# States of the samples layer by layer, weights after x, the final factor per token: an eight-core decoder trunk

## The diff under test

The samples' states are prepared for one layer at a time, in phase A of that layer's even step: the convolution's state in unit 1, the five pooling pieces in units 2 to 6. Before step 0 GpSimd waits for twelve of x's sixteen loads before it issues the first weight tile; all of x is transposed and both norms taken before the mods, whose tiles come as shift, scale, shift, scale; the first projection of each step waits for one chunk of h at a time. In the final norm ScalarE multiplies x by final_g, the sums of squares come out with tokens on partitions (four columns in place of 512), and the factor is applied when the transposed rows are copied out of PSUM; the second half's first tile and the samples move into wout of step 7. The last 15 rows of the pooling's input are copied from a result that is there, not projected again, and the matmul with the block before writes only the 16 columns that it can change.

The order of the norms and of the first tiles:

```diff
-PIECES = [(l, g, w, c0, nc) for l in range(L) for g, w in enumerate(POOL_WIN) for c0, nc in (((0, 64), (64, 64)) if w == 16 else ((0, 128),))]
+PIECES = [(g, w, c0, nc) for g, w in enumerate(POOL_WIN) for c0, nc in (((0, 64), (64, 64)) if w == 16 else ((0, 128),))]
...
+def state_no(l, i):
+    return 1 + 6 * l + (1 if l else 0) + i + 1
...
+RMS = [(i, ti) for i in range(NSTEP + 1) for ti in range(NT[i])] + [(9, 0), (9, 2), (9, 1)]
+RMS_NO = {k: x for x, k in enumerate(RMS)}
...
 def rms_no(i, ti):
-    return TB[i] + ti
...
-STREAM = [(0, "a", t) for t in range(4)]
+    return RMS_NO[i, ti]
...
+STREAM = [(0, "a", t) for t in (0, 2, 1, 3)]
```

TensorE:

```diff
                 for k in range(8):
                     x_group(0, k)
-                pe.wait_ge(at["cc",].free, 1)
-                mod(0, 0)
                 pe.wait_ge(v_const, 1)
-                rms(0, 0)
                 for k in range(8, 16):
                     x_group(0, k)
-                mod(0, 1)
+                rms(0, 0)
                 rms(0, 1)
-                mod(0, 2)
-                mod(0, 3)
...
+                pe.wait_ge(at["cc",].free, 1)
+                for t in (0, 2, 1, 3):
+                    mod(0, t)
...
+            def first_project(n, b, slot, blk_of_kc, ti):
+                c0, wd, _ = TILES[n][ti]
+                for kc in range(KC):
+                    pe.wait_ge(a_h, 16 * n + 8 * ti + kc + 1)
+                    ins = pe.matmul(b.ap[:, 0:wd], slot[:, blk_of_kc(kc) * 128:(blk_of_kc(kc) + 1) * 128], hT[:, kc, c0:c0 + wd], start=kc == 0, stop=kc == KC - 1)
                 return ins
...
-                    if m == 0:
-                        h_ready(n, ti)
                     for c in (3, 2, 1, 0):
                         b = begin(("A", n, m, ti, c))
-                        project(b, slot, lambda kc: kc * 4 + c, c0, wd).then_inc(b.full, 1)
+                        if m == 0 and c == 3:
+                            first_project(n, b, slot, lambda kc: kc * 4 + c, ti).then_inc(b.full, 1)
+                        else:
+                            project(b, slot, lambda kc: kc * 4 + c, c0, wd).then_inc(b.full, 1)
...
                     if n == 0:
                         x_group(1, 2 * u)
                         x_group(1, 2 * u + 1)
-                        if u < 4:
-                            pe.wait_ge(ld_st, 16 * (u + 2))
-                            transposes(("sconv", u), lambda p: [(p[:, q * NS:(q + 1) * NS], st32[0:NS, q * 128:(q + 1) * 128]) for q in range(8)], ident[0:NS, 0:NS])
+                    if sup == 0 and u == 1:
+                        pe.wait_ge(ld_st, 16 * state_no(l, 0))
+                        transposes(("sconv", l), lambda p: [(p[:, q * NS:(q + 1) * NS], st32[0:NS, q * 128:(q + 1) * 128]) for q in range(8)], ident[0:NS, 0:NS])
...
-                    if n == 0 and u in (2, 7):
-                        spool(u // 4)
+                    if sup == 0 and u == 0:
+                        spool(l)
                 if sup:
-                    rows_of(("poolp", n), slot, SUPTOK - 15, 15)
...
-                        ins = pe.matmul(o, prev, ptb[:, g * 4 + 1, :], start=False, stop=True)
+                        ins = pe.matmul(o[:, 0:16], prev, ptb[:, g * 4 + 1, 0:16], start=False, stop=True)
...
+            def rms_rows(i, ti):
+                b = begin(("rms", i, ti))
+                nt = min(128, TILES[i][ti][1])
+                for kc in range(KC):
+                    pe.wait_ge(a_sq, 8 * rms_no(i, ti) + kc + 1)
+                for blk in range(1 if ti == 2 else 4):
+                    for kc in range(KC):
+                        ins = pe.matmul(b.ap[0:nt, blk:blk + 1], sqs[kc][:, blk * 128:blk * 128 + nt], ones[:, 0:1], start=kc == 0, stop=kc == KC - 1)
+                ins.then_inc(b.full, 1)
...
-                pe.wait_ge(v_fin, 8 * (rms_no(8 + i, blk // 4) - TB[8]) + 8)
+                pe.wait_ge(a_fin, 8 * fin_no(8 + i, blk // 4) + 4 * half + 4)
...
                 for j in range(KC):
                     wo(n, j, 1)
-                    if n == 7 and j == 3:
-                        rms(9, 0)
+                    if n == 7 and j == 1:
+                        rms_rows(9, 0)
+                    if n == 7 and j == 4:
+                        rms_rows(9, 2)
+                    if n == 7 and 2 <= j < 6:
+                        y_group(1, 2 * j - 4)
+                        y_group(1, 2 * j - 3)
+                    if n == 7 and j == 6:
+                        for half in range(2):
+                            pe.wait_ge(a_fin, 8 * fin_no(9, 2) + 4 * half + 4)
+                            transposes(("YS", half), lambda p: [(p[0:NS, i * 128:(i + 1) * 128], xT[1][:, half * 4 + i, SUPTOK:NTS]) for i in range(4)], ident[:, :])
...
             def finish():
-                for k in range(8):
+                for k in (8, 10, 12, 14):
                     y_group(1, k)
-                rms(9, 1)
-                rms(9, 2)
-                for k in range(8, 16):
+                rms_rows(9, 1)
+                for k in (9, 11, 13, 15):
                     y_group(1, k)
```

ScalarE:

```diff
+            def final_g(i, ti, chunks):
+                c0, wd, _ = TILES[i][ti]
+                for kc in chunks:
+                    act.wait_ge(a_sq, 8 * rms_no(i, ti) + kc + 1)
+                    act.activation(out=xT[i % 2][:, kc, c0:c0 + wd], in_=xT[i % 2][:, kc, c0:c0 + wd], func=AF.Copy, scale=col(O_FG + kc)).then_inc(a_fin, 1)
...
+                    if sup and k == 7:
+                        o, c = OUT["poolp", n]
+                        act.wait_ge(st_out[o], 16 * (c - 1))
+                        act.activation(out=cxb[:, k, :], in_=b.ap[:, :], func=AF.Copy)
+                        act.activation(out=outb[o][96:128, :], in_=b.ap[96:128, :], func=AF.Copy).then_inc(b.free, 1)
...
+                act.wait_ge(v_fin, fin_no(8 + i, blk // 4) + 1)
...
+                act.activation(out=dst, in_=b.ap[:, :], func=AF.Copy, scale=fin[:, blk % 4, 1 + blk // 4:2 + blk // 4]).then_inc(b.free, 1)
...
             def wout(n):
                 if n < 7:
                     h_add(n + 1, 0, range(4, 8))
                     h_add(n + 1, 1, range(KC))
-                else:
-                    for blk in range(4, 8):
-                        y_half(0, blk)
-                    squares(9, 0, range(KC))
+                    return
+                for j in range(KC):
+                    if j % 2:
+                        y_half(0, 4 + j // 2)
+                    squares(9, 0, (j,))
+                    final_g(9, 0, (j,))
+                squares(9, 2, range(KC))
+                final_g(9, 2, range(KC))
+                for j in range(KC):
+                    squares(9, 1, (j,))
+                    final_g(9, 1, (j,))
+                    if 3 <= j < 7:
+                        y_half(1, j - 3)
```

VectorE:

```diff
-                dve.wait_ge(ld_cols, 16)
-                mod(0, 0)
-                rms(0, 0)
                 for blk in range(4, 8):
                     x_half(0, blk)
-                mod(0, 1)
+                rms(0, 0)
                 rms(0, 1)
-                mod(0, 2)
-                mod(0, 3)
-                dve.wait_ge(v_mod, 2)
                 x_ready(0, 0)
-                h_scale(0, 0, range(KC))
                 x_ready(0, 1)
+                dve.wait_ge(ld_cols, 16)
+                for i in range(2):
+                    mod(0, i)
+                    mod(0, 2 + i)
+                    dve.wait_ge(v_mod, 2 * i + 2)
+                    h_scale(0, 0, range(4 * i, 4 * i + 4))
                 h_scale(0, 1, range(KC))
...
-                        if u < 4:
-                            sconv(u)
-                        else:
-                            pool_state(u - 4)
+                    if sup == 0 and u == 1:
+                        sconv(l)
+                    if sup == 0 and 2 <= u < 7:
+                        pool_state(l, u - 2)
...
-                    if n == 0:
-                        pool_state(4 + k_)
-                        if k_ in (2, 7):
-                            spool(k_ // 4)
+                    if sup == 0 and k_ == 0:
+                        spool(l)
...
-                    to_out("poolp", n, 15)
...
+            def rms_rows(i, ti):
+                b = at["rms", i, ti]
+                nt, nb = (NS, 1) if ti == 2 else (128, 4)
+                dve.wait_ge(b.full, b.n)
+                dve.tensor_scalar(out=fin[0:nt, 0:nb, 0], in0=b.ap[0:nt, 0:nb], scalar1=1.0 / D, scalar2=EPS, op0=ALU.mult, op1=ALU.add).then_inc(b.free, 1)
+                dve.wait_ge(b.free, b.n)
+                rsqrt(fin[0:nt, 0:nb, 0], fin[0:nt, 0:nb, 1 + ti], fin[0:nt, 0:nb, 4], 2, v_fin)
...
+                dve.wait_ge(v_fin, fin_no(8 + i, blk // 4) + 1)
...
+                dve.tensor_scalar(out=dst, in0=b.ap[:, :], scalar1=fin[:, blk % 4, 1 + blk // 4:2 + blk // 4], scalar2=None, op0=ALU.mult).then_inc(b.free, 1)
...
+                    if n == 7 and j == 1:
+                        rms_rows(9, 0)
```

(119 more changed lines are left out.)

89 lines of the change are left out of this document (31 added, 58 removed).

## The computation

```python
mod = silu(c) @ w_ada + b_ada
shift, scale, gate = split(mod, 3)
h = rmsnorm(x, norm_g) * (1 + scale) + shift
a_b, a_c, a_h, a_g, b_u, b_v, b_g, c_x, c_g, m_a, m_b, m_c = split(h @ w_in)
y_a = a_b * short_conv(a_c * a_h, conv_prev) * silu(a_g)          # width 3
y_b = gelu(b_u) * spatial_gate(layernorm(gelu(b_v))) * silu(b_g)  # chunks of 128
y_c = (pool_means(c_x, pool_prev) @ pool_w + pool_b) * pool_scale * silu(c_g)  # windows 2, 4, 8, 16
merged = sum(sigmoid(m_i) * (y_i @ w_branch[i]) for i in (a, b, c))
x = x + gate * (merged @ w_out)
...
y = rmsnorm(x, final_g)   # after the last layer
```

## Where the time went without the edit

| | before |
|---|---|
| median time | 2643.86 us |
| three runs | 2641.16, 2643.86 and 2901.91 us |
| profiled execution, its own time | 2644.38 us |
| its span (slowest core) | 2642.7 us (cores from 2624.2) |
| busy TensorE, VectorE, ScalarE | 2503.6 (95%), 1572.7 (60%), 867.8 us (33%) |
| chain that ended last | TensorE 89%, DMA 5%, VectorE 4%, issue 1%, ScalarE 1% |

### Its profile

The page is one execution under the profiler, slowest core; times in us unless marked ns, Lnnn a source line. Parts: engine busy times, 40 slices in busy tenths (PEclk is TensorE's granted clock), DMA queues, the critical chain, the costliest instruction groups (busy, mean ns, idle before and its releaser), DMA issues.

```text
span 2642.7 us, 45179 instructions; the slowest of 8 cores (2624.2 to 2642.7 us)
## 1 busy us (share of the span) xinstructions
PE 2503.6 (95%) x15264; PEld 1209.8 (46%) x15264; DVE 1572.7 (60%) x2991; ACT 867.8 (33%) x1603; POOL 98.7 (4%) x190
## 2 busy tenths in 40 slices
PE   3887799999999999999999999999999999999995
PEld 2433344454444444445444444445444444445453
DVE  2756456665565556655566556656576555666666
ACT  2422223333333323433233333333323332333322
POOL 0000000000000000000000000000000000000000
PEclk8898899999999999999999999999999999999997
DMA  9463455334444355233454345243453434343332
GB/s 193 94 121 64 81 103 105 69 65 75 88 92 80 65 109 102 46 75 70 95 110 79 64 84 116 49 86 69 93 107 53 93 70 78 69 78 71 60 88 81
DMA packets 47048, 224.06 MB, mean 85 GB/s; under 512 B 7093, under 2 KB 12277, under 8 KB 23210
## 3 DMA queue, kind: packets, MB, share of 16 engines
q0 software_dynamic: 26784, 194.00, 40.6%
q1 hardware_dynamic: 20042, 27.17, 3.4%
HBM read 405.10 MB, written 12.00 MB: 158 GB/s over the span
## 4 chain that ended last, share of the span: by engine, by line
PE 89%; DMA 5%; DVE 4%; issue 1%; ACT 1%; SPq 0%; DVEq 0%; POOL 0%; ACTq 0%; POOLq 0%
PE bk L323 27%; PE bk L483 26%; PE bk L491 13%; PE bk L330 9%; PE bk L526 8%; DMA sb_outs<-spool 3%; PE bk L271 2%; PE bk L295 1%; DMA sb_m<-xp 1%; DMA sb_yB<-xp 1%; DMA sb_slot<-wm 1%; PE bk L396 1%; PE bk L287 1%; DVE sb_rstd L953 1%; PE bk L457 0%
## 5 line engine op out<-in xcount | busy, mean ns | idle before, releaser
L323 PE MATMUL bk<-sb_hT,sb_slot 128*128 128x512 bf16 (+1 forms) x4608 | 840.9, 335 | 13.8 <-ACT sb_hT L591 13.7
L483 PE MATMUL bk<-sb_hT,sb_slot 128*128 128x512 bf16 (+1 forms) x3840 | 757.2, 338 | 0.0
L323 PEld LDWEIGHTS bk<-sb_hT,sb_slot 128*128 128x128 bf16 x4608 | 380.2, 98 | 439.1 <-issue 30.6
L1143 DVE SCALAR_TENSOR_TENSOR sb_tmp<-sb_tmp,bk 128x512 f32<-128x512 f32 (+1 forms) x480 | 279.9, 583 | 409.6 <-PE bk L491 354.6
L483 PEld LDWEIGHTS bk<-sb_hT,sb_slot 128*128 128x128 bf16 x3840 | 326.0, 97 | 360.4 <-issue 1.7
L760 ACT ACTIVATE sb_tmp<-bk 128x512 f32<-128x512 f32 (+1 forms) x480 | 245.6, 513 | 735.3 <-PE bk L483 653.2
L330 PE MATMUL bk<-sb_slot,sb_hT 128*128 128x512 bf16 (+2 forms) x1088 | 261.4, 387 | 2.0 <-DMA sb_slot<-wm 1.9
L526 PE MATMUL bk<-sb_m,sb_slot 128*128 128x512 bf16 (+1 forms) x1280 | 232.1, 338 | 0.4
L1292 POOL DMA_DIRECT2D sb_slot<-wm x160 | 84.7, 531 | 2108.4 <-PE bk L323 611.9
L526 PEld LDWEIGHTS bk<-sb_m,sb_slot 128*128 128x128 bf16 x1280 | 107.0, 98 | 119.4 <-issue 1.9
L330 PEld LDWEIGHTS bk<-sb_slot,sb_hT 128*128 128x128 bf16 (+2 forms) x1088 | 101.2, 99 | 123.1 <-issue 12.8
(11 more groups left out here) (159 smaller groups left out, 1993.6 us busy)
## 6 DMA issues: line engine op xcount, KB each, us to landing
sb_slot<-wm POOLq DMA_DIRECT2D x160, 1024.0 KB, 9.9
sb_slot<-wa POOLq DMA_DIRECT2D x24, 1024.0 KB, 9.0
sb_yB<-xp SPq DMA_DIRECT2D x20, 256.0 KB, 9.6
yp<-sb_outs SPq DMA_DIRECT2D x16, 256.0 KB, 2.2
sb_m<-xp SPq DMA_DIRECT2D x8, 256.0 KB, 31.9
sb_yB<-sguw SPq DMA_DIRECT2D x4, 512.0 KB, 16.1
sb_yB<-lnv SPq DMA_DIRECT2D x8, 256.0 KB, 7.3
yp<-sb_yB SPq DMA_DIRECT2D x8, 256.0 KB, 2.2
```

The lines of the kernel that those rows point to most:

```text
L323: ins = pe.matmul(b.ap[:, o:o + wd], slot[:, blk_of_kc(kc) * 128:(blk_of_kc(kc) + 1) * 128], hT[:, kc, c0:c0 + wd], start=kc == 0, stop=kc ...
L483: ins = pe.matmul(b.ap[:, 0:wd], slot[:, p * 128:(p + 1) * 128], hT[:, kc, c0:c0 + wd], start=kc == 0, stop=kc == KC - 1)
L1143: dve.scalar_tensor_tensor(out=o[:, 0:wd], in0=t[:, 0:wd], scalar=1.0, in1=p.ap[:, 0:wd], op0=ALU.add, op1=ALU.mult).then_inc(p.free, 1)
```

## A guess before measuring

TensorE was taken to bound the kernel, except at the start, step 0 and the end. Gains of 20 (start) + 34 (pooling pieces) + 20 (end) + 13 (less work) = 87 us gave 2557 us, range 2533 to 2592.

## Measured

The kernel now needs 1.5% less time.

| | before | after |
|---|---|---|
| undisturbed runs | 2641.16, 2643.86 us | 2602.60, 2602.66 us |
| ratio, 95% interval | | 0.985 (0.981 to 0.989) |
| span of the profiled execution | 2642.7 us | 2601.1 us |
| busy TensorE, VectorE, ScalarE | 2503.6, 1572.7, 867.8 us | 2475.5, 1531.5, 890.3 us |

The kernel became 1.5% faster, about 40 us, where 87 us were forecast.

A forecast was written before the change was run, and what follows sets the result against it.

The forecast's parts named there:

- The start: Before step 0's first projection, 74.1 us: x alone first, transposes and norms while w_ada lands; 20 us less.
- Fifteen pieces of pooling state: Phases A of steps 2, 4 and 6: one piece per unit of about 10 us, mostly hidden, costing 6 us.
- Step 0: Step 0, 363 us against 296: 50 us come with twenty pooling pieces; five remain, with 10 us left there.
- The end: End, 43.7 us: per-token factors shorten VectorE's chains and the first half moves under the projection; 20 us less.
- less work: TensorE: four 15-row projections fewer (7 us), 16 columns for 128 in half the pool matmuls (6 us); 13 us.
- The way to no gain: Fifteen moved pieces take 15 us each, unhidden: 75 us back, about 2626 us; within 2% had 0.08, slower 0.02.

## Looking back

### Why the prediction was wrong

The time came out at 2602.6 us, not 2557, and outside the range of 2533 to 2592: faster, as forecast, but by a little under half of what was forecast, 1.5%. The forecast had given 0.90 to a gain of over 2% and 0.08 to the outcome that came. The main cause is that small loads, in two places, are issued just as weight tiles of 1 MB fill the DMA engines, and land late enough for TensorE to stand: the first loads of x's second half (15.7 us of waiting in unit 0 of step 0) and the last of the five pieces of the samples' pooling state (23.2 us in steps 2, 4 and 6). With x's second half loaded earlier, through four buffers, and the last piece summed later, the kernel took 2548.5 us, 54 us less. That is 92 us under the kernel before as it was measured beside it, where 87 were forecast; but this kernel also loads x sooner than the kernel before did, so not all of the 92 us belong to the change itself.

Step by step:

- The start was to get 20 us shorter, with x alone first and the weights held back: this step failed. The first projection did come 13.2 us earlier, at 60.99 us (5.4 us of this by the hold, 7.8 by the new order alone), but unit 0 then waited 14.2 us for x's second half, whose first loads took 61.4 and 64.1 us to land, and it was done 1.7 us later than before. Of the bytes, the forecast was right that they stay: the DMA engines are as full as before until about 84 us (their busy shares add up to 78 us by 90 us, against 81 before). What failed is that it looked at the wait up to the first projection and not at what the held tiles then meet: they start together with the gate weights and x's second half. With the hold alone taken out the kernel was not slower (2592.9 to 2597.7 us), and the same two loads landed in 6.4 and 6.6 us. With x's second half loaded ahead of the other loads, into four buffers, the wait went, and three of four runs took 16 us less; with the order changed and two buffers kept, it only moved by one unit.
- Fifteen pieces of pooling state moved into later steps were to cost 6 us: this step failed too, by 24 us. Those three steps took 29.7 us more than before. The forecast set the time of a piece, 8 to 16 us, against the length of a unit, about 10 us. Those 8 to 16 us are not of pieces but of larger copies from the same tensor; pieces took between 2.6 us, with nothing else under way, and 18.7 us, beside weight tiles, in the kernel before. What counted was which piece meets the tiles. Four of five are hidden. The fifth is issued 6.6 us after three weight tiles, whose slots come free in one burst near the end of phase A; it took 17.0 to 19.1 us and in step 2 was needed within 6. With that one piece summed two units into the next phase the kernel took 2572 us, 30 us less, nearly all of it in these steps, which then took 878.7 us, as before.
- Step 0 was to get 40 us shorter without fifteen of its pieces: near. The part of step 0 behind unit 0 took 37.6 us less, though a load of x's second half was still waited for there at 150 us (8.1 us; 6.3 before).
- The end was to get 20 us shorter: right, 22.8 us. What is left behind the last projection fell from 43.7 to 13.5 us, and the stretch from the last merge to there, which took over work from it, grew from 39.6 to 47.0. TensorE's 26.1 us of waiting for the wide scaling are gone; 7.8 us of waiting for the copies out of PSUM came in their place.
- TensorE was to have 13 us less work: right in the odd steps, 12.6 us in four of them; in the even ones the loss covers it.
- The way to no gain was 75 us for pieces that each take longer than their unit: the mechanism was near, the size not; only one piece in five was exposed. Its 15 us a piece came from the same misreading.

Why small loads take so long beside weight tiles is not shown by a run of its own; counts give an estimate. The gate weights are 512 KB in 1024 rows and took 56.2 us; a fifth piece is 240 rows and took 17.9 us. If the rows are spread evenly over the 16 DMA engines, 64 and 15 for each, that is about 0.9 and 1.2 us a row. A packet of the weights' queue takes 0.66 us of an engine (42.6% of 16 engines over 2601 us, 26784 packets), or 0.71 us in the stretch of the fifth piece. So each small row would wait for one packet of weights, or two. While the fifth piece was under way, from 779 to 800 us, the queues' shares of the engines were these (queue, packets, MB, share):

```profile
q0 software_dynamic: 467, 3.43, 98.0%
q1 hardware_dynamic: 256, 0.06, 2.2%
```

The Trainium skill says in "DMA: Bandwidth & Descriptors", section "Queues, rings and completion order", that each DMA engine goes round the queues that have work and changes only between packets. The trace is in line with that and no proof of it: 0.9 to 1.2 us a row beside 0.66 to 0.71 us a packet.

That what stands before a load in its own queue counts as well was tested: with x's first two loads put ahead of the gate weights they landed 12.5 and 20.2 us after their issue, in place of 61.4 and 64.1.

What wasn't tried: the same pieces in fewer and longer rows, weight tiles that come free one at a time, and the two moved loads without the hold. Whether either of the first two would hide the fifth piece in its old place stays open.

### What to carry to other kernels

When an early stage gets faster, ask what the next stage waits for before counting the gain: where DMA is full, the first thing needed behind the held transfers gets the wait. Transfers that are held back do not vanish; look at which loads they start together with. For a load that is issued late beside a ring of large tiles, look for the moments in which several tiles are issued at once; one piece in five, in the wrong place, cost 30 us. Before a landing time is used as a price, make sure which transfers it belongs to. And where a buffer is used again only after its reader, order in the queue alone doesn't help: the next load is late instead.

### What the runs showed that was not expected

A 256 KB load of x, which landed in 2.5 us at best, took 64.1 us when its queue held 1024 short rows before it while weight tiles streamed; behind the same 1024 rows, but with no weight tile issued beside them, it took 6.4 us. And eight idle microseconds of TensorE in a busy stretch cost about 1.5 us more behind them: sixteen matmuls took 5.15 us instead of 3.62, at a granted clock of 0.68 in the 5.6 us behind the gap and 1.00 after that.
